# Last layer norm of a decoder layer: residual rows, both expert results and their sum in PSUM for every tile, row sums from ScalarE

## The chip, the cores and the metric

The kernel runs on one core of one Trainium2 chip. The metric is the device time of one execution in microseconds (us). The profile is one execution taken by the hardware profiler. Engines are named PE (TensorE's matmuls), PEld (TensorE's weight loads, which overlap PE), DVE (VectorE), ACT (ScalarE), POOL (GpSimd) and SP (SyncE, which here only issues DMAs).

## What is computed

A decoder layer for 512 prompt rows and 64 sample rows of width 1024: a mixer (differential attention beside a linear recurrence), a first layer norm, a mixture of 32 experts, and a last layer norm. The change touches only the end:

```python
tok = concatenate([xp.reshape(-1, D_MODEL), xs.reshape(-1, D_MODEL)])   # 576 rows
f = _hier_moe(tok, ...)                  # each row: two experts, weighted
xp = _layer_norm(DEEPNORM_ALPHA * xp + f[:n_p].reshape(xp.shape), ln2_g[l], ln2_b[l])
xs = _layer_norm(DEEPNORM_ALPHA * xs + f[n_p:].reshape(xs.shape), ln2_g[l], ln2_b[l])
...
def _layer_norm(x, g, b):
    mu = mean(x); var = mean(square(x - mu))
    return (x - mu) * rsqrt(var + LN_EPS) * g + b
```

All data here is float32.

## The kernel before

The 576 rows are five tiles, t = 0 to 4: four of 128 rows and one of 64. Each engine has one instruction stream, written out by hand; semaphores are the only order between engines, and on an engine nothing overtakes.

The experts come first. SP loads weights, PE multiplies, ACT copies each pair's result (L1354), and POOL scatters it by row into a DRAM table `y_rows` (L655). Behind the last weight load SP issues four loads, all counted on the semaphore `s_ln2`: the residual rows `x` (L473, L474; after the first layer norm they were kept in DRAM) and the norm's gain and shift `lng`, `lnb`, spread over all partitions (L475, L476). So `s_ln2` reaches 64 when the last of these has landed. Then SP waits for the last scatter and issues one gather a tile (L484): `yg[t]` holds, for each row of the tile, both expert results, and `s_yg[t]` tells that they are there.

The last norm, before the change, has two forms:

- Tiles 0 and 1 (`DVE_SUMS = 2`): DVE scales `x` by ALPHA once for both (L1817), then adds the two weighted results in two wide steps a tile (L1845); the second one gives the row sums.
- Tiles 2 to 4: PE multiplies each result by a diagonal matrix of its row weights (`diag`, made by DVE at L1813) and adds both in PSUM (L1131: four matmuls a tile, two results by two halves of 512 columns). DVE makes ALPHA * x + that sum and the row sums in one wide step (L1849).

Then, for every tile: `centre` (L1823, DVE: the negative mean, one column), `gain` (L1830, DVE: (x - mean) * g), on ACT the sum of squares (L1369, `Square` with row sums) and the root (L1371, `Sqrt`), and `close` (L1836 and L1837, DVE: reciprocal, then times it plus b). SP stores the tile after `close` (L490, L492). DVE's order in a turn is sum, centre(t), close(t - 1), gain(t).

Before its first tile PE runs ten matmuls into PSUM bank 7 that nobody reads (L1122), as soon as the diagonals are there. I call them the filling matmuls. Each float32 matmul call over 512 columns is two rows in the profile: ten calls are x20, and twelve calls (three tiles of four) are x24.

Of the kernel before, what the change touches and what calls it, by code (L numbers as in the profile page):

```python
# [21 lines left out]
ALU, ACT, AX = mybir.AluOpType, mybir.ActivationFunctionType, mybir.AxisListType  # L22

P = 128
D, SEQ, NB, SD, PAST, PAGE = 1024, 512, 8, 8, 1024, 128
# [3 lines left out]
NT = (T + P - 1) // P  # L29
KD = D // P  # L30
NH, W = 4, 512
# [21 lines left out]
ALPHA, EPS, LRU_C = 2.0 ** 0.25, 1e-5, 8.0  # L53
# [20 lines left out]
A_MOE = RING * 2 * TILEW  # L74
# [5 lines left out]
A_LN = A_X + NT * D  # L80
A_SM = A_LN + 2 * D
A_END = 53180
DVE_SUMS = 2


def build(nc, A, O):
    es = ExitStack()
    with es:
        def sem(name):
            return es.enter_context(nc.semaphore(name))  # L90

        arena = es.enter_context(nc.sbuf_tensor("arena", [P, A_END], F32))
        ps = es.enter_context(nc.psum_tensor("ps", [P, 8, 512], F32))
# [3 lines left out]
        def area(at, *dims):  # L97
            n = 1
            for d in dims:
                n *= d  # L100
            v = arena[:, at:at + n]
            if len(dims) == 2:
                v = v.rearrange("p (a b) -> p a b", b=dims[1])
            if len(dims) == 3:
                v = v.rearrange("p (a b c) -> p a b c", b=dims[1], c=dims[2])
            return v
# [34 lines left out]
        x = area(A_X, NT, D)  # L141
        A_SPARE = A_X
        assert A_SPARE + TILEW <= A_LN + D
        lng, lnb = area(A_LN, D), area(A_LN + D, D)
# [42 lines left out]
        ysb = [area(at, D) for at in (A_MOE + 2 * D + 6 * P, A_MORE + 2 * D, A_MORE + 3 * D)]  # L187
        assert A_MOE + 2 * D + 6 * P + 2 * W <= A_MORE
        yg = area(0, NT, 2, D)
        diag = area(A_MOE, 2 * NT, P)  # L190
        out2 = area(2 * NT * D, NT, D)
        sqr = area(3 * NT * D, 2, D)
        assert (3 * NT + 2) * D <= A_MOE
# [1 line left out]
        ident = small(P)  # L195
# [17 lines left out]
        wgt = small(2, NT)  # L213
        nhalf = small(NT)
        pw = small(NT)
        ssum, nmean, ssq, rstd2 = [small(NT) for _ in range(4)]
        eps2 = small(1)
# [69 lines left out]
        s_ln2 = sem("ln2_params_in")  # L287
# [11 lines left out]
        s_yi = sem("store_index")  # L299
        s_diag = sem("weights_on_diagonals"); s_yw = sem("rows_weighed")  # L300
        s_yg = [sem(f"y_gathered{i}") for i in range(NT)]
        s_mv2 = sem("ln2_mean"); s_sq2 = sem("ln2_squares")
        s_turn = sem("pool_turns"); s_sturn = sem("sync_turns")
        s_fin = sem("result_ready"); s_res = sem("result_stored")

        def rows(t):
            return P if t < NT - 1 else TS
# [8 lines left out]
        for i in range(NT - 1):  # L316
            n = min(NH, W // ((i + 1) * P))
# [380 lines left out]
        def _(pe):  # L698
            mm, tr = nc.tensor.matmul, nc.tensor.transpose
# [31 lines left out]
            for n, c in enumerate(ORDER[:-1]):  # L731
                if n:
                    pe.wait_ge(s_win[n % 2], 16 * (n // 2 + 1) + (0 if n % 2 else 32))
                if c != V_:
                    for m in range(4):
                        b = bank_free()
                        if n == 0 and m == 0:

                            for h in range(2):
# [9 lines left out]
                                for k in range(KD):  # L749
                                    last = mm(ps[:, b + h, 0:HALF], win[0][:, k, 0:P], xT[:, k, h * HALF:(h + 1) * HALF], start=k == 0, stop=k == KD - 1)  # L750
                        if n == 0 and m == 1:
                            pe.wait_ge(s_win[0], 48)
                        for k in range(KD if n or m else 0):
                            for h in range(2):
                                last = mm(ps[:, b + h, 0:HALF], win[n % 2][:, k, m * P:(m + 1) * P], xT[:, k, h * HALF:(h + 1) * HALF],  # L755
                                          start=k == 0, stop=k == KD - 1)
                        last.then_inc(s_pj, 1)
                        if n == 0 and m == 0:

                            pe.wait_ge(s_par, 16 * 7)  # L760
                            for t in range(4):
                                last = tr(ps[:, 6, t * 40:(t + 1) * 40], rows_in[0:40, t * P:(t + 1) * P], ident[0:40, 0:40])
# [355 lines left out]


            pe.wait_ge(s_diag, 1)  # L1120
            for _ in range(10):
                mm(ps[:, 7, :], ident, diag[:, 0:4, :].rearrange("p a b -> p (a b)"), start=True, stop=True)  # L1122
            for t in range(DVE_SUMS, NT):
                r = rows(t)
                pe.wait_ge(s_yg[t], 16)
                if t >= DVE_SUMS + 2:

                    pe.wait_ge(s_mv2, t - 1)
                for h in range(2):
                    for k in range(2):  # L1130
                        last = mm(ps[0:r, 2 * (t % 2) + h, :], diag[0:r, k * NT + t, 0:r], yg[0:r, t, k, h * W:(h + 1) * W], start=k == 0, stop=k == 1)  # L1131
                last.then_inc(s_yw, 1)


        @block.scalar
        def _(act):
# [226 lines left out]
                    pair(full_rounds(act, slot + 1), slot)  # L1363


            for t in range(NT):
                r = rows(t)
                act.wait_ge(s_mv2, t + 1)
                a.activation(sqr[0:r, t % 2, :], x[0:r, t, :], ACT.Square, bias=nmean[0:r, t:t + 1], accum_out=ssq[0:r, t:t + 1]).then_inc(s_sq2, 1)  # L1369
                act.wait_ge(s_sq2, 2 * t + 1)  # L1370
                a.activation(rstd2[0:r, t:t + 1], ssq[0:r, t:t + 1], ACT.Sqrt, scale=1.0 / D, bias=eps2[0:r, :]).then_inc(s_sq2, 1)  # L1371


        @block.vector
        def _(dve):
# [3 lines left out]
            def link(ins):  # L1379

                cnt[0] += 1
                ins.then_inc(s_ch, 1)
                dve.wait_ge(s_ch, cnt[0])
# [426 lines left out]
            dve.wait_ge(s_y, pairs)  # L1810
            dve.wait_ge(s_xa, pairs + 1)
            for n in range(2 * NT):
                last = v.tensor_scalar(diag[:, n, :], ident, wgt[:, n // NT, n % NT:n % NT + 1], None, ALU.mult)  # L1813
            last.then_inc(s_diag, 1)

            dve.wait_ge(s_ln2, 64)
            link(v.tensor_scalar(x[:, 0:DVE_SUMS, :], x[:, 0:DVE_SUMS, :], ALPHA, None, ALU.mult))  # L1817

            link(v.memset(eps2, EPS))

            def centre(t):
                r = rows(t)
                last = v.tensor_scalar(nmean[0:r, t:t + 1], ssum[0:r, t:t + 1], -1.0 / D, None, ALU.mult)  # L1823
                last.then_inc(s_mv2, 1)

            def gain(t):

                r = rows(t)
                dve.wait_ge(s_mv2, t + 1)
                link(v.scalar_tensor_tensor(out=out2[0:r, t, :], in0=x[0:r, t, :], scalar=nmean[0:r, t:t + 1], in1=lng[0:r, :], op0=ALU.add, op1=ALU.mult))  # L1830

            def close(t):

                r = rows(t)
                dve.wait_ge(s_sq2, 2 * t + 2)
                link(v.reciprocal(rstd2[0:r, t:t + 1], rstd2[0:r, t:t + 1]))  # L1836
                v.scalar_tensor_tensor(out=out2[0:r, t, :], in0=out2[0:r, t, :], scalar=rstd2[0:r, t:t + 1], in1=lnb[0:r, :],  # L1837
                                       op0=ALU.mult, op1=ALU.add).then_inc(s_fin, 1)

            for t in range(NT):  # L1840
                r = rows(t)
                if t < DVE_SUMS:
                    dve.wait_ge(s_yg[t], 16)
                    for k in range(2):
                        link(v.scalar_tensor_tensor(out=x[:, t, :], in0=yg[:, t, k, :], scalar=wgt[:, k, t:t + 1], in1=x[:, t, :],  # L1845
                                                    op0=ALU.mult, op1=ALU.add, accum_out=ssum[:, t:t + 1] if k else None))
                else:
                    dve.wait_ge(s_yw, t - DVE_SUMS + 1)
                    link(v.scalar_tensor_tensor(out=x[0:r, t, :], in0=x[0:r, t, :], scalar=ALPHA,  # L1849
                                                in1=ps[0:r, 2 * (t % 2):2 * (t % 2) + 2, :].rearrange("p a b -> p (a b)"),  # L1850
                                                op0=ALU.mult, op1=ALU.add, accum_out=ssum[0:r, t:t + 1]))
                centre(t)
                if t:
                    close(t - 1)
                gain(t)
            close(NT - 1)


_INS = ['x_prompt', 'x_sample', 'cache_k', 'cache_v', 'state_h', 'state_conv', 'page_table',
# [28 lines left out]
```

## Time and profile before

| | |
|---|---|
| median of 3 runs | 699.65 us (698.48 to 700.14) |
| the profiled execution, its own time | 696.74 us |
| its span (first to last instruction) | 695.1 us |
| PE busy, share of the span | 604.1 us, 87% |
| DVE busy | 267.1 us, 38% |
| ACT busy | 158.5 us, 23% |
| mean granted clock of TensorE | 0.984 of full speed |

The span and the time lie 1.6 us apart: what runs around the first and last instruction. Shares are means over a program of very different stages; the change touches only the last 38 us, so what matters is who waits for whom there. A row of the timeline gives start, duration, engine, line, operation, operands, and in brackets how long the engine was idle before it and what ended that. PEclk in the view by stretches is the clock that TensorE was granted: 1.00 is 2.4 GHz, 0.50 is 1.2 GHz.

### The profile page before, as it was taken

The numbers are of one execution on the slowest core, as the hardware profiler recorded it, in microseconds if no ns is written. First come the engines' busy times: TensorE is split into PE (matmuls) and PEld (weight loads), VectorE is DVE, ScalarE is ACT, GpSimd is POOL, SyncE is SP. The second block draws the span as 40 slices with busy tenths as digits, with TensorE's granted clock in tenths as the row PEclk, the third lists the DMA queues.
The fourth block names the chain that finished last, engine by engine and source line by source line (L and its number), as shares of the span: only waits on it lengthen the run. The fifth ranks groups of instructions, "written<-read, shape, count | busy, mean of one in ns | idle before, by whom it ended". The sixth has DMA issues, their size and how long they took to land.

```text
span 695.1 us, 10925 instructions
## 1 busy us (share of the span) xinstructions
PE 604.1 (87%) x3948; PEld 390.5 (56%) x3948; DVE 267.1 (38%) x566; ACT 158.5 (23%) x321; POOL 104.5 (15%) x189
## 2 busy tenths in 40 slices
PE   6999999997997789899999889898998777777674
PEld 5777677455666577665554546566565443444331
DVE  1562259318555555544735661111011000000267
ACT  2001452125235344341000111111111111111122
POOL 6000000012104343500100012121121111110100
PEclk9999999999999999999999899999999999999997
DMA  9630301328107889950498959999999999999683
GB/s 252 212 104 20 121 1 36 116 91 318 62 1 246 321 295 384 394 196 1 171 425 346 397 223 370 420 415 417 414 416 417 417 419 414 417 417 411 236 300 124
DMA packets 57135, 186.93 MB, mean 269 GB/s; under 512 B 10643, under 2 KB 14739, under 8 KB 48386
## 3 DMA queue, kind: packets, MB, share of 16 engines
q1 hardware_dynamic: 43440, 151.44, 56.4%
q0 software_dynamic: 11328, 29.01, 11.3%
q10 hardware_dynamic: 2322, 5.90, 2.1%
q8 instruction: 27, 0.44, 0.3%
q14 instruction: 18, 0.15, 0.1%
HBM read 176.80 MB, written 18.42 MB: 281 GB/s over the span
## 4 chain that ended last, share of the span: by engine, by line
PE 67%; SPq 12%; DMA 6%; DVE 6%; issue 5%; ACT 3%; ACTq 0%; POOLq 0%; DVEq 0%
PE ps L755 12%; PE ps L1081 10%; PE ps L1005 6%; PE ps L1104 6%; SPq L410 4%; PE ps L804 4%; PE ps L769 4%; PE ps L876 4%; DMA arena<-in_w_down_e_dram 4%; SPq L406 3%; PE ps L888 2%; SPq L407 2%; PE ps L912 2%; PE ps L958 2%; PE ps L1031 2%
## 5 line engine op out<-in xcount | busy, mean ns | idle before, releaser
L1081 PE MATMUL ps<-arena 128*64 128x256 f32 x1088 | 122.5, 380 | 17.8 <-DMA arena<-in_w_up_e_dram 17.0
L1081 PEld LDWEIGHTS ps<-arena 128*64 128x64 f32 x1088 | 87.8, 137 | 57.3 <-DMA arena<-in_w_up_e_dram 18.5
L1802 DVE TENSOR_TENSOR arena<-ps,arena 128x128 f32<-128x128 f32 x34 | 9.9, 291 | 203.9 <-ACT arena L1347 203.9
L755 PE MATMUL ps<-arena 128*128 128x288 f32 x352 | 85.9, 407 | 0.1
L1104 PE MATMUL ps<-arena 128*64 128x512 f32 x272 | 62.1, 597 | 23.2 <-DMA arena<-in_w_down_e_dram 10.9
L755 PEld LDWEIGHTS ps<-arena 128*128 128x128 f32 x352 | 66.7, 190 | 18.8 <-issue 0.5
L1104 PEld LDWEIGHTS ps<-arena 128*64 128x64 f32 x272 | 21.5, 136 | 52.9 <-issue 52.9
L547 POOL DMA_DIRECT2D arena<-in_cache_v_dram x64 | 34.6, 541 | 60.4 <-issue 37.8
L655 POOL DMA_INDIRECT y_rows<-arena x17 | 17.2, 1012 | 171.4 <-ACT arena L1354 154.9
L1005 PE MATMUL ps<-arena 128*128 128x512 f32 x96 | 42.7, 596 | 0.0
L876 PE MATMUL ps<-arena 128*128 128x128 f32 x256 | 36.2, 280 | 2.9 <-ACT arena L1284 2.1
L1354 ACT COPY arena<-ps 128x1024 f32<-128x1024 f32 x17 | 17.2, 1012 | 85.5 <-PE ps L1104 85.5
L804 PE MATMUL ps<-arena 128*128 128x288 f32 x128 | 33.2, 412 | 3.4 <-ACT arena L1211 3.3
L1347 ACT ACTIVATE arena<-ps 128x128 f32<-128x128 f32 x34 | 9.4, 277 | 115.6 <-PE ps L1081 115.6
L876 PEld LDWEIGHTS ps<-arena 128*128 128x128 f32 x256 | 27.6, 140 | 12.9 <-issue 5.6
L804 PEld LDWEIGHTS ps<-arena 128*128 128x128 f32 x128 | 23.7, 190 | 14.4 <-ACT arena L1211 7.6
L1005 PEld LDWEIGHTS ps<-arena 128*128 128x128 f32 x96 | 17.8, 190 | 19.9 <-issue 19.8
L769 PE MATMUL ps<-arena 128*128 128x512 f32 x64 | 28.2, 593 | 0.0
L1284 ACT COPY arena<-ps 128x512 f32<-128x512 f32 x32 | 18.7, 586 | 36.1 <-PE ps L876 36.1
L1569 DVE COPY arena<-ps 128x512 f32<-128x512 f32 x32 | 22.1, 689 | 11.3 <-PE ps L876 11.2
L631 POOL DMA_INDIRECT arena<-x_rows,arena x18 | 18.6, 1032 | 43.7 <-issue 26.3
L556 POOL DMA_DIRECT2D out_k_prompt_dram<-arena x4 | 2.2, 557 | 132.9 <-ACT arena L1202 132.9
(322 smaller groups left out, 772.8 us busy)
## 6 DMA issues: line engine op xcount, KB each, us to landing
arena<-in_w_gate_e_dram SPq DMA_DIRECT2D x34, 1024.0 KB, 16.3
arena<-in_w_up_e_dram SPq DMA_DIRECT2D x34, 1024.0 KB, 23.6
arena<-in_w_down_e_dram SPq DMA_DIRECT2D x34, 1024.0 KB, 24.7
arena<-in_cache_k_dram SPq DMA_DIRECT2D x64, 256.0 KB, 7.7
arena<-in_cache_v_dram POOLq DMA_DIRECT2D x64, 256.0 KB, 6.6
arena<-in_w_in_dram SPq DMA_DIRECT2D x4, 2048.0 KB, 8.4
arena<-in_w_out_dram SPq DMA_DIRECT2D x2, 2048.0 KB, 15.9
x_rows<-arena ACTq DMA_DIRECT2D x8, 512.0 KB, 8.8
```

The lines of the kernel that those rows point to most:

```text
L406: sp.dma_start(arena[:, at:at + GUW // 2], wg[bass.ds(e * D, D), :].rearrange("(p k) f -> p (k f)", p=P)).then_inc(done, 16)
L410: sp.dma_start(area(at, 2, D), wd[bass.ds(e * FE, FE), :].rearrange("(a p) d -> p a d", p=P)).then_inc(done, 16)
L547: q.dma_start(vpages[b % 3][g_], cv[bass.ds(at[g_] * PAGE, PAGE), :]).then_inc(s_vin[b % 3], 16)
L755: last = mm(ps[:, b + h, 0:HALF], win[n % 2][:, k, m * P:(m + 1) * P], xT[:, k, h * HALF:(h + 1) * HALF], start=k == 0, stop=k == KD - 1)
L769: last = mm(ps[:, b, :], xT[:, k, t * P:(t + 1) * P], win[n % 2][:, k, :], start=k == 0, stop=k == KD - 1)
L804: last = mm(ps[:, 5, 0:HALF], win[0][:, k, m * P:(m + 1) * P], xT[:, k, h * HALF:(h + 1) * HALF], start=k == 0, stop=k == KD - 1)
L876: last = tr(ps[:, 3 + g % 2, h * P:(h + 1) * P], kpages[b % 3][g][:, h * P:(h + 1) * P], ident)
L1005: last = mm(ps[:, at + h, :], cat[:, k, t * P:(t + 1) * P], wout[:, k, h * W:(h + 1) * W], start=k == 0, stop=k == KD - 1)
L1081: last = mm(ps[fh * 64:fh * 64 + 64, u, 0:256], xTm[:, k, u * CAP:(u + 1) * CAP], gu[:, :, k, fh * P:(fh + 1) * P], start=k == 0, stop=k = ...
L1104: last = mm(ps[u * 64:u * 64 + 64, 5 + dh, :], hT[u][:, fh * CAP:(fh + 1) * CAP], dn[u][:, fh, dh * W:(dh + 1) * W], start=fh == 0, stop=f ...
L1284: a.copy(kT[:, :, g * P:(g + 1) * P], ps[:, 3, :].rearrange("p (h c) -> p h c", h=NH)).then_inc(s_ktc[0], 1)
L1569: v.tensor_copy(kT[:, :, g * P:(g + 1) * P], ps[:, 4, :].rearrange("p (h c) -> p h c", h=NH)).then_inc(s_ktc[1], 1)
```

## The change

A further diagonal `adiag` holds ALPHA. For every tile PE first multiplies the residual rows by `adiag` into the tile's two PSUM banks (`residual(t)`, two matmul calls), and the two weighted results are added on top (four calls). Tile t uses banks 2 * (t % 4) and the next; tile 4 uses tile 0's banks and waits until ACT has read them (`s_sum`). The residuals of tiles 0 and 1 stand ahead of the filling matmuls, those of tiles 2 and 3 behind the results of tiles 0 and 1, that of tile 4 ahead of its own results. ACT copies each sum from PSUM to `x` with its row sums (`sums`), and `sums(t + 1)` stands ahead of `spread(t)`, the squares and root. DVE loses its sums and the scaling (L1817), and keeps `gain` and `close`.

```diff
--- before.py
+++ after.py
@@ -80,7 +80,6 @@
 A_LN = A_X + NT * D
 A_SM = A_LN + 2 * D
 A_END = 53180
-DVE_SUMS = 2
 
 
 def build(nc, A, O):
@@ -187,7 +186,7 @@
         ysb = [area(at, D) for at in (A_MOE + 2 * D + 6 * P, A_MORE + 2 * D, A_MORE + 3 * D)]
         assert A_MOE + 2 * D + 6 * P + 2 * W <= A_MORE
         yg = area(0, NT, 2, D)
-        diag = area(A_MOE, 2 * NT, P)
+        diag, adiag = area(A_MOE, 2 * NT, P), area(A_MOE + 2 * NT * P, P)
         out2 = area(2 * NT * D, NT, D)
         sqr = area(3 * NT * D, 2, D)
         assert (3 * NT + 2) * D <= A_MOE
@@ -299,7 +298,7 @@
         s_yi = sem("store_index")
         s_diag = sem("weights_on_diagonals"); s_yw = sem("rows_weighed")
         s_yg = [sem(f"y_gathered{i}") for i in range(NT)]
-        s_mv2 = sem("ln2_mean"); s_sq2 = sem("ln2_squares")
+        s_mv2 = sem("ln2_mean"); s_sq2 = sem("ln2_squares"); s_sum = sem("row_sums")
         s_turn = sem("pool_turns"); s_sturn = sem("sync_turns")
         s_fin = sem("result_ready"); s_res = sem("result_stored")
 
@@ -1118,18 +1117,29 @@
 
 
             pe.wait_ge(s_diag, 1)
+            pe.wait_ge(s_ln2, 64)
+
+            def residual(t):
+                r = rows(t)
+                for h in range(2):
+                    mm(ps[0:r, 2 * (t % 4) + h, :], adiag[0:r, 0:r], x[0:r, t, h * W:(h + 1) * W], start=True, stop=False)
+
+            residual(0)
+            residual(1)
             for _ in range(10):
                 mm(ps[:, 7, :], ident, diag[:, 0:4, :].rearrange("p a b -> p (a b)"), start=True, stop=True)
-            for t in range(DVE_SUMS, NT):
+            for t in range(NT):
                 r = rows(t)
                 pe.wait_ge(s_yg[t], 16)
-                if t >= DVE_SUMS + 2:
-
-                    pe.wait_ge(s_mv2, t - 1)
+                if t == NT - 1:
+                    pe.wait_ge(s_sum, 1)
+                    residual(t)
                 for h in range(2):
                     for k in range(2):
-                        last = mm(ps[0:r, 2 * (t % 2) + h, :], diag[0:r, k * NT + t, 0:r], yg[0:r, t, k, h * W:(h + 1) * W], start=k == 0, stop=k == 1)
+                        last = mm(ps[0:r, 2 * (t % 4) + h, :], diag[0:r, k * NT + t, 0:r], yg[0:r, t, k, h * W:(h + 1) * W], start=False, stop=k == 1)
                 last.then_inc(s_yw, 1)
+                if t + 2 < NT - 1:
+                    residual(t + 2)
 
 
         @block.scalar
@@ -1363,12 +1373,29 @@
                     pair(full_rounds(act, slot + 1), slot)
 
 
-            for t in range(NT):
+            def total(t):
+                return ps[0:rows(t), 2 * (t % 4):2 * (t % 4) + 2, :].rearrange("p a b -> p (a b)")
+
+            def sums(t):
+                r = rows(t)
+                act.wait_ge(s_yw, t + 1)
+                a.activation(x[0:r, t, :], total(t), ACT.Copy, accum_out=ssum[0:r, t:t + 1]).then_inc(s_sum, 1)
+
+            def spread(t):
                 r = rows(t)
                 act.wait_ge(s_mv2, t + 1)
+                act.wait_ge(s_sum, t + 1)
                 a.activation(sqr[0:r, t % 2, :], x[0:r, t, :], ACT.Square, bias=nmean[0:r, t:t + 1], accum_out=ssq[0:r, t:t + 1]).then_inc(s_sq2, 1)
-                act.wait_ge(s_sq2, 2 * t + 1)
-                a.activation(rstd2[0:r, t:t + 1], ssq[0:r, t:t + 1], ACT.Sqrt, scale=1.0 / D, bias=eps2[0:r, :]).then_inc(s_sq2, 1)
+                act.wait_ge(s_sq2, 3 * t + 1)
+                a.activation(rstd2[0:r, t:t + 1], ssq[0:r, t:t + 1], ACT.Sqrt, scale=1.0 / D, bias=eps2[0:r, :]).then_inc(s_sq2, 2)
+
+            sums(0)
+            spread(0)
+            sums(1)
+            for t in range(1, NT):
+                if t + 1 < NT:
+                    sums(t + 1)
+                spread(t)
 
 
         @block.vector
@@ -1810,50 +1837,43 @@
             dve.wait_ge(s_y, pairs)
             dve.wait_ge(s_xa, pairs + 1)
             for n in range(2 * NT):
-                last = v.tensor_scalar(diag[:, n, :], ident, wgt[:, n // NT, n % NT:n % NT + 1], None, ALU.mult)
-            last.then_inc(s_diag, 1)
-
+                v.tensor_scalar(diag[:, n, :], ident, wgt[:, n // NT, n % NT:n % NT + 1], None, ALU.mult)
+            v.tensor_scalar(adiag, ident, ALPHA, None, ALU.mult).then_inc(s_diag, 1)
+
+            link(v.memset(eps2, EPS))
             dve.wait_ge(s_ln2, 64)
-            link(v.tensor_scalar(x[:, 0:DVE_SUMS, :], x[:, 0:DVE_SUMS, :], ALPHA, None, ALU.mult))
-
-            link(v.memset(eps2, EPS))
 
             def centre(t):
                 r = rows(t)
-                last = v.tensor_scalar(nmean[0:r, t:t + 1], ssum[0:r, t:t + 1], -1.0 / D, None, ALU.mult)
-                last.then_inc(s_mv2, 1)
+                dve.wait_ge(s_sum, t + 1)
+                v.tensor_scalar(nmean[0:r, t:t + 1], ssum[0:r, t:t + 1], -1.0 / D, None, ALU.mult).then_inc(s_mv2, 1)
 
             def gain(t):
 
                 r = rows(t)
                 dve.wait_ge(s_mv2, t + 1)
-                link(v.scalar_tensor_tensor(out=out2[0:r, t, :], in0=x[0:r, t, :], scalar=nmean[0:r, t:t + 1], in1=lng[0:r, :], op0=ALU.add, op1=ALU.mult))
+                link(v.scalar_tensor_tensor(out=out2[0:r, t, :], in0=x[0:r, t, :],
+                                            scalar=nmean[0:r, t:t + 1], in1=lng[0:r, :], op0=ALU.add, op1=ALU.mult))
 
             def close(t):
 
                 r = rows(t)
-                dve.wait_ge(s_sq2, 2 * t + 2)
+                dve.wait_ge(s_sq2, 3 * t + 3)
                 link(v.reciprocal(rstd2[0:r, t:t + 1], rstd2[0:r, t:t + 1]))
                 v.scalar_tensor_tensor(out=out2[0:r, t, :], in0=out2[0:r, t, :], scalar=rstd2[0:r, t:t + 1], in1=lnb[0:r, :],
                                        op0=ALU.mult, op1=ALU.add).then_inc(s_fin, 1)
 
-            for t in range(NT):
-                r = rows(t)
-                if t < DVE_SUMS:
-                    dve.wait_ge(s_yg[t], 16)
-                    for k in range(2):
-                        link(v.scalar_tensor_tensor(out=x[:, t, :], in0=yg[:, t, k, :], scalar=wgt[:, k, t:t + 1], in1=x[:, t, :],
-                                                    op0=ALU.mult, op1=ALU.add, accum_out=ssum[:, t:t + 1] if k else None))
-                else:
-                    dve.wait_ge(s_yw, t - DVE_SUMS + 1)
-                    link(v.scalar_tensor_tensor(out=x[0:r, t, :], in0=x[0:r, t, :], scalar=ALPHA,
-                                                in1=ps[0:r, 2 * (t % 2):2 * (t % 2) + 2, :].rearrange("p a b -> p (a b)"),
-                                                op0=ALU.mult, op1=ALU.add, accum_out=ssum[0:r, t:t + 1]))
+            for t in range(2):
                 centre(t)
-                if t:
-                    close(t - 1)
                 gain(t)
-            close(NT - 1)
+                if t == 0:
+                    close(0)
+            for t in range(1, NT):
+                if t + 1 < NT:
+                    centre(t + 1)
+                close(t)
+                if t + 1 < NT:
+                    gain(t + 1)
 
 
 _INS = ['x_prompt', 'x_sample', 'cache_k', 'cache_v', 'state_h', 'state_conv', 'page_table',
```

What stands in each engine's program follows, with the semaphores that a row waits for; names of semaphores are those of the code (`weights_on_diagonals` is `s_diag`, `ln2_params_in` is `s_ln2`, `y_gathered2` is `s_yg[2]`, `ln2_mean` is `s_mv2`, `row_sums` is `s_sum`, `rows_weighed` is `s_yw`, `ln2_squares` is `s_sq2`, `dve_chain` is DVE's wait for its own last step). A row with xN counts matmul calls. Line numbers of the changed program are its own.

PE before, from the filling matmuls (L1122) to the end of its program, with the results of tiles 2 to 4 (L1131):

```order
L1122 MATMUL ps<-arena 128x512 [waits weights_on_diagonals]
L1122 MATMUL ps<-arena 128x512 x9
L1131 MATMUL ps<-arena 128x512 [waits y_gathered2]
L1131 MATMUL ps<-arena 128x512 x3
L1131 MATMUL ps<-arena 128x512 [waits y_gathered3]
L1131 MATMUL ps<-arena 128x512 x3
L1131 MATMUL ps<-arena 64x512 [waits ln2_mean,y_gathered4]
L1131 MATMUL ps<-arena 64x512 x3
```

PE now, the same place: the residuals (L1125), the filling matmuls (L1130) and the results (L1139) of tiles 0, 1 and 2:

```order
L1125 MATMUL ps<-arena 128x512 [waits ln2_params_in,weights_on_diagonals]
L1125 MATMUL ps<-arena 128x512 x3
L1130 MATMUL ps<-arena 128x512 x10
L1139 MATMUL ps<-arena 128x512 [waits y_gathered0]
L1139 MATMUL ps<-arena 128x512 x3
L1125 MATMUL ps<-arena 128x512 x2
L1139 MATMUL ps<-arena 128x512 [waits y_gathered1]
L1139 MATMUL ps<-arena 128x512 x3
L1125 MATMUL ps<-arena 128x512 x2
L1139 MATMUL ps<-arena 128x512 [waits y_gathered2]
L1139 MATMUL ps<-arena 128x512 x3
```

The last row of tile 2 is followed by tile 3's four calls, and tile 4's two residual and four result calls end the program. From the filling matmuls on, PE's program had 22 calls and now has 40; its first row now also waits for the four loads behind `s_ln2`.

ACT before, its last rows, tiles 3 and 4 (squares L1369, root L1371):

```order
L1369 ACTIVATE arena<-arena 128x1024 [waits ln2_mean]
L1371 ACTIVATE arena<-arena 128x1 [waits ln2_squares]
L1369 ACTIVATE arena<-arena 64x1024 [waits ln2_mean]
L1371 ACTIVATE arena<-arena 64x1 [waits ln2_squares]
L88 UNCONDITIONAL_BRANCH
```

ACT now, its last rows, with the copy of tile 4's sum (L1382), then squares and root (L1388, L1390) of tiles 3 and 4:

```order
L1382 ACTIVATE arena<-ps 64x1024 [waits rows_weighed]
L1388 ACTIVATE arena<-arena 128x1024 [waits row_sums,ln2_mean]
L1390 ACTIVATE arena<-arena 128x1 [waits ln2_squares]
L1388 ACTIVATE arena<-arena 64x1024 [waits row_sums,ln2_mean]
L1390 ACTIVATE arena<-arena 64x1 [waits ln2_squares]
```

The copy of tile 4, which waits for PE's last matmul, now stands ahead of the squares and root of tile 3.

DVE before, from the sum of tile 4 (L1849) to its last step:

```order
L1849 SCALAR_TENSOR_TENSOR arena<-arena,ps 64x1024 [waits rows_weighed,dve_chain]
L1823 TENSOR_SCALAR arena<-arena 64x1 [waits dve_chain]
L1836 RECIPROCAL arena<-arena 128x1 [waits ln2_squares]
L1837 SCALAR_TENSOR_TENSOR arena<-arena 128x1024 [waits dve_chain]
L1830 SCALAR_TENSOR_TENSOR arena<-arena 64x1024 [waits ln2_mean]
L1836 RECIPROCAL arena<-arena 64x1 [waits ln2_squares,dve_chain]
L1837 SCALAR_TENSOR_TENSOR arena<-arena 64x1024 [waits dve_chain]
```

DVE now, the same place (mean L1849, reciprocal L1862, close L1863, gain L1855):

```order
L1849 TENSOR_SCALAR arena<-arena 64x1 [waits row_sums,dve_chain]
L1862 RECIPROCAL arena<-arena 128x1 [waits ln2_squares]
L1863 SCALAR_TENSOR_TENSOR arena<-arena 128x1024 [waits dve_chain]
L1855 SCALAR_TENSOR_TENSOR arena<-arena 64x1024 [waits ln2_mean]
L1862 RECIPROCAL arena<-arena 64x1 [waits ln2_squares,dve_chain]
L1863 SCALAR_TENSOR_TENSOR arena<-arena 64x1024 [waits dve_chain]
```

The wide sum at the head is gone, and the mean waits for ACT's copy; the rest of the order is as it was.

## Rows read from the trace of the kernel before

**Rows 1.** The page's head, the profiled execution.
```profile
span 695.1 us, 10925 instructions
```

**Rows 2.** Chain of waits, the end: start us, us, what.
```profile
672.97 5.10 PE ps L1131 x8
...
678.17 1.24 DVE arena L1849 x2
...
690.44 1.28 DVE arena L1837
```

**Rows 3.** Timeline, 640 to 696 us, PE, PEld and DVE.
```profile
657.51 2.05 DVE L1813 TENSOR_SCALAR arena<-arena 128x128 f32<-128x128 f32 x10 [4.60 <-PE ps L1104]
...
659.61 8.85 PE L1122 MATMUL ps<-arena 128*128 128x512 f32 x20 [2.23 <-DVE arena L1813]
...
660.57 0.19 PEld L1122 LDWEIGHTS ps<-arena 128*128 128x128 f32 x1 [0.24 <-issue]
661.00 0.19 PEld L1122 LDWEIGHTS ps<-arena 128*128 128x128 f32 x1 [0.24 <-issue]
...
662.12 1.23 DVE L1817 TENSOR_SCALAR arena<-arena 128x2048 f32<-128x2048 f32 x1 [2.57 <-DMA arena<-in_ln_b_dram]
...
672.97 12.09 PE L1131 MATMUL ps<-arena 128*128 128x512 f32 x24 [4.51 <-DMA arena<-y_rows]
...
673.98 0.34 PEld L1131 LDWEIGHTS ps<-arena 128*128 128x128 f32 x1 [0.52 <-issue]
...
674.84 0.34 PEld L1131 LDWEIGHTS ps<-arena 128*128 128x128 f32 x1 [0.52 <-issue]
```

**Rows 4.** SP's line L484, the five gathers: starts, and times to landing.
```profile
L484 SPq DMA_DIRECT2D arena<-y_rows x5: 377/471/783, 662.8 to 665.1; - x5
...
DMA to landing us min/median/max: 5.0/9.2/13.2
```

**Rows 5.** Stretches: us, PE, PEld, DVE, ACT, POOL busy, PEclk, DMA share, GB/s.
```profile
385.60:389.30 3.70, 2.92 (x24) 2.71 (x24) 0.48 (x2) 1.66 (x2) 0.00 (x0) 0.51 0.94 351
389.30:392.40 3.10, 3.10 (x5) 1.52 (x5) 2.59 (x12) 0.00 (x0) 0.00 (x0) 0.50 1.03 423
...
681.40:685.00 3.60, 3.60 (x9) 0.99 (x8) 3.50 (x7) 1.31 (x3) 0.00 (x0) 1.00 0.36 146
685.00:686.00 1.00, 0.06 (x1) 0.00 (x0) 1.00 (x2) 0.22 (x1) 0.00 (x0) 1.00 0.16 61
686.00:695.00 9.00, 0.00 (x0) 0.00 (x0) 5.55 (x9) 1.54 (x3) 0.00 (x0) 0.50 0.40 139
```
**Rows 6.** The same view, two further stretches.
```profile
673.00:675.70 2.70, 2.70 (x4) 1.15 (x5) 2.59 (x6) 1.38 (x3) 0.00 (x0) 0.50 1.07 350
...
406.00:409.50 3.50, 3.50 (x6) 1.40 (x5) 2.81 (x16) 0.00 (x0) 1.15 (x1) 0.52 0.89 322
```

**Rows 7.** Timeline, ACT and DVE: the copy from PSUM, then the end.
```profile
657.54 1.01 ACT L1354 COPY arena<-ps 128x1024 f32<-128x1024 f32 x1 [5.38 <-PE ps L1104]
...
687.57 0.14 DVE L1836 RECIPROCAL arena<-arena 128x1 f32<-128x1 f32 x1
687.67 1.15 ACT L1369 ACTIVATE arena<-arena 64x1024 f32<-64x1024 f32 x1 [2.45 <-DVE arena L1823]
687.75 1.28 DVE L1837 SCALAR_TENSOR_TENSOR arena<-arena 128x1024 f32<-128x1024 f32 x1
...
688.95 1.27 DVE L1830 SCALAR_TENSOR_TENSOR arena<-arena 64x1024 f32<-64x1024 f32 x1
688.95 0.29 ACT L1371 ACTIVATE arena<-arena 64x1 f32<-64x1 f32 x1
690.25 0.15 DVE L1836 RECIPROCAL arena<-arena 64x1 f32<-64x1 f32 x1
```

**Rows 8.** Groups by line, 660 to 696 us: busy us, mean ns | idle before.
```profile
L1845 DVE SCALAR_TENSOR_TENSOR arena<-arena 128x1024 f32<-128x1024 f32 x4 | 5.1, 1285 | 4.5 <-DMA arena<-y_rows 4.4
...
L1849 DVE SCALAR_TENSOR_TENSOR arena<-arena,ps 128x1024 f32<-128x1024 f32 (+1 forms) x3 | 3.7, 1217 | 0.8 <-PE ps L1131 0.7
```

## The prediction

> **What bounds the kernel now.** I read the chain of waits from its end first. It runs back from the last `close` over DVE's wide steps to tile 2's first results on PE, and from there to the gathers [rows 2]: PE takes 5.10 us for tile 2 from 672.97 on, and then DVE alone sets the pace, with sum, `close` and `gain` in turn. The reader is to see that L1849 is on that chain and that the end lies 3.4 us behind the last `close` (690.44 + 1.28 = 691.72, against a span of 695.1 [rows 1, 2]).
>
> Second, the timeline of the same stretch [rows 3], for what PE does before its first tile. Its filling matmuls begin at 659.61, when the diagonals are done, and end at 668.46; then it waits 4.51 us for a gather. So they cost nothing now. DVE meanwhile waits until 662.12 for the shift `lnb`, the last of the four loads on `s_ln2`. PE does not wait for these loads. Two rows of weight loads in a row give PE's pitch at full clock, 661.00 - 660.57 = 0.43 us for each of the two rows of a matmul call; the 20 filling rows took 8.85, which is 20 x 0.43 and 0.25 for the start and end of the pipeline. PE ends at 672.97 + 12.09 = 685.06, 10.0 us ahead of the end of the span.
>
> Third, the gathers [rows 4]: the last one is issued at 665.1 and lands after 13.2, at 678.3.
>
> Fourth, the clock by stretches [rows 5, 6]: after PE's 4.51 us wait it is 0.50 from 673.0 to 675.7, and rows come 0.86 apart (674.84 - 673.98) [rows 3].
>
> **The change: what it removes.** DVE loses the scaling, 1.2 us [rows 3], four wide steps of tiles 0 and 1, 5.1, and three of tiles 2 to 4, 3.7 [rows 8]: 10.0 us, most of which set the end. That this shortens the time takes a PE that delivers sums early enough.
>
> **What it adds to PE.** From the filling matmuls on there are 40 calls where there were 22: 80 rows in place of 44, so 36 x 0.43 = 15.5 us more on an engine that had 4.5 us of idle time there. And they start later. The first residual now waits for `s_ln2`, at 662.12, as DVE did; the diagonals, with one more step of 2.05 / 10 = 0.2 us for `adiag`, are ready at about 659.8 and are covered by that wait by 2.3 us (without this cover the step would cost its 0.2). Behind the waiting residual, on PE, stand the filling matmuls and all five tiles. Nothing can pass.
>
> The queue then runs without a gap. 8 rows of residuals and 20 filling rows end, at full clock, at 662.12 + 28 x 0.43 = 674.2; the gather of tile 0 has landed by then, at 662.8 + 5.0 = 667.8 [rows 4], where DVE before waited 4.4 us for it [rows 8]. Tile 0's results end 8 rows later, tile 1's come after 4 rows of residual and so on; the gathers are all there at 678.3, before tile 1's results start at about 680. So no tile waits for a DMA, and the wait of tile 4's residual for ACT's first copy is over some 10 us before PE gets there. PE's end is 662.12 + 80 x 0.43 + 0.25 = 696.8 at full clock.
>
> **The clock at the start.** PE's idle time before its first row grows from 2.23 us [rows 3], after which the rows were at 0.43 at once, to 662.12 - (659.61 - 2.23) = 4.7 us. The nearest row is the 4.51 us wait, after which 2.7 us ran at half clock and so lost half of that, 1.35; another stretch at 0.52 lasted 3.5 us and lost 1.7 [rows 6]; the longest, 385.6 to 392.4, is 6.8 us [rows 5] and would lose 3.4. I take 1.5, with 0 and 3.4 as the ends. PE's end is then 698.3, and that is 13.2 us later than before.
>
> **What follows PE's end.** Steps from [rows 7] but for the first: 0.10 to start after PE (672.97 + 5.10 = 678.07, DVE at 678.17 [rows 2]); ACT's copy with row sums; then, because of ACT's order, squares and root of tile 3 (1.28 from start to start, and 0.29); 0.05 to DVE; reciprocal 0.18, `close` of tile 3 1.20, `gain` of tile 4 1.30, reciprocal 0.19, `close` of tile 4 1.28; and 3.4 to the end. ACT's squares of tile 4 run beside DVE's steps. The copy with row sums is not in the trace: the plain copy of 1024 columns from PSUM took 1.01, the squares with row sums 1.28 from start to start; I take 1.2, ends 1.0 and 1.3. The sum is 0.10 + 1.2 + 1.57 + 0.05 + 0.18 + 1.20 + 1.30 + 0.19 + 1.28 + 3.4 = 10.5, against 10.0 before.
>
> The Trainium skill, page "ScalarE: Activation LUTs", section "What ACT_TABLE_LOAD costs", gives an ACTIVATE without operands in memory 186 ns and 0.833 ns a column; an estimate by that page is 1.04 us for this copy, and with it the sum would be 0.2 shorter.
>
> For tiles 0 to 3 ACT has 1.2 + 1.57 = 2.8 us of work a tile, DVE some 3.1 (mean, `close`, `gain`), PE 12 or 8 rows, 5.2 or 3.4 us. Both stay hidden under PE. If PE were twice as fast they would set the pace. SP's and POOL's orders are as before; stores of tiles 0 to 3 leave before the end.
>
> **The sum.** PE's end 698.3 and 10.5 behind it give 708.8, against the span of 695.1 [rows 1]: 13.7 us more. The profiled execution's own time is 696.74, so 710.4 for one like it; the median of the runs is 699.65, 2.9 above, and with the same 13.7 the time is 713.3. Within 0.2% is about what a measurement of this kernel can tell from no change.
>
> **Rivals.**
>
> 1. *The clock falls again in tile 4.* Its rows work on 64 x 64 operands. Before, PE's rows of this form ran at 1.00 from 681.4 to 685.0, and the clock fell at 686.0, 4.6 us after they began [rows 5]. Now they are 12 rows, 5.2 us: if the fall comes as late, the last 0.6 us of work are at half clock, +0.6; if it comes right behind the eight rows that ran before, +1.7: 715.0. For it: at 385.6 the clock stands at 0.51 with PE busy 2.92 of 3.70 us [rows 5], so a busy PE alone does not hold it. Against: no such fall came within 3.6 us. The Trainium skill, page "TensorE: Matmul & The Clock Gate", section on the HAM clock gate, says that activity releases the throttle and idleness brings it back; by that rule a PE without a gap would keep 2.4 GHz through tile 4, and the sum would stand as it is. The row at 385.6 goes against it as far as narrow work is concerned.
>
> 2. *No fall at the start.* The 2.23 us wait before speaks for it, the 4.51 us wait against. 1.5 less: 711.8.
>
> 3. *The clock stays low* through residuals and filling rows: 28 x 0.43 = 12.0 us more, 1.5 of it counted: 723.8. Against it: full clock was back after 2.7 us of work at 673.0.
>
> 4. *PE's queue is hidden, and DVE's 10.0 us come back* (faster). Then the last gather sets the end: 678.3, eight rows and 0.25 are 682.0, with 10.5 behind it 692.5: 2.6 us less, 697.0. It needs residuals and filling rows out of the way when the gathers land; the turning point against the time before is a PE end of 684.6, and so rows at 0.26 us in place of 0.43. For it is only that PE was not on the chain before 672.97; against it is every full-clock row of these matmuls. Somewhere between, at rows of about 0.26, lies no change.
>
> **Chances and range.** Forecast 0.68, with its own range 711.9 to 714.5 (the copy's ends, 0.7 us for the loads' landing, and the spread of the runs before, 698.48 to 700.14); rival 1 0.16; rival 2 0.08; rival 3 0.03; rival 4 0.03; no change 0.02. Slower holds 0.95. From 711.0, below rival 2, to 716.0, above rival 1 with the longest start, nearly all but 0.15 is held; rival 3 and 4 are left out.
>
> **What would show it.** In the profile after: PE's first residual at about 662, with idle time ended by the shift's load; PE without a gap to about 698; tile 0's results at about 675.7 although its gather landed near 668; ACT waiting for PE and DVE for ACT at every tile; the chain of waits on PE from 662 on, and on DVE only for three wide steps at the end. Rows at 0.43, but for a few at 0.86 at the start; in tile 4 the clock. The prediction is wrong if PE shows a gap before tile 0 or between tiles, if residual rows have another pitch, or if the loads land much earlier than 662.

## The result, and the profile after

The changed kernel takes 713.39 us (median of 4 runs, 712.39 to 714.45), the kernel before 699.89 (4 runs beside it, 698.48 to 700.98). The ratio is 1.0197, with a 95% interval of 1.0176 to 1.0218: 13.5 us slower, where 13.7 were forecast.

The spans of the two profiled executions, 712.8 and 695.1, differ by 17.7, which is more. A part of that is not the change's: in the execution after, the last expert's matmuls ended 3.6 us later (PE's first row behind them starts at 665.80 after 4.83 us idle, so at 660.97; before, 659.61 - 2.23 = 657.38 [rows 3]). The experts' program is the same in both, and among the variants below, with that same program, this moment lies between 657.42 and 660.58. So I compare stretches from there, from PE's last expert row to the end of the span, which I call the tail: 37.7 us before, 51.8 after. All runs below are given by it too. A tail is read from one profiled execution, a time is the median of several.

The chain of waits of the changed kernel, its end (start us, us, what), answers to [rows 2]:

```profile
647.86 17.81 DMA arena<-in_ln_b_dram
...
665.80 5.75 PE ps L1125 x8
671.54 8.58 PE ps L1130 x20
680.13 3.43 PE ps L1139 x8
683.56 1.72 PE ps L1125 x4
685.28 3.43 PE ps L1139 x8
688.71 1.72 PE ps L1125 x4
690.43 6.87 PE ps L1139 x16
697.29 1.86 PE ps L1125 x4
699.15 3.45 PE ps L1139 x8
...
705.48 1.28 DVE arena L1863
706.76 1.20 DVE arena L1855
...
708.18 1.28 DVE arena L1863
```

Before, PE stood on this chain for 5.1 us and DVE's steps followed. Now the chain begins with the load of the shift, runs through every one of PE's 80 rows, 36.8 us without a gap, and comes to DVE for three wide steps at the end. The filling matmuls (L1130), free before, are 8.58 us of it.

The timeline of the same execution shows who waits:

```profile
663.06 0.22 DVE L1841 TENSOR_SCALAR arena<-arena 128x128 f32<-128x128 f32 x1
...
665.80 5.75 PE L1125 MATMUL ps<-arena 128*128 128x512 f32 x8 [4.83 <-DMA arena<-in_ln_b_dram]
...
683.60 1.02 ACT L1382 ACTIVATE arena<-ps 128x1024 f32<-128x1024 f32 x1 [21.46 <-PE ps L1139]
...
684.85 0.15 DVE L1849 TENSOR_SCALAR arena<-arena 128x1 f32<-128x1 f32 x1 [21.56 <-ACT arena L1382]
...
702.62 1.02 ACT L1382 ACTIVATE arena<-ps 64x1024 f32<-64x1024 f32 x1 [2.66 <-PE ps L1139]
...
703.64 1.13 ACT L1388 ACTIVATE arena<-arena 128x1024 f32<-128x1024 f32 x1
```

DVE and ACT stand idle for 21.5 us until tile 0's sum is there, and ACT waits for PE again before tile 4. The last two rows of ACT also give the cost of the new copy: 1.02 us to the start of what follows.

By stretches (us, PE, PEld, DVE, ACT, POOL busy, PEclk, DMA share, GB/s), answering to [rows 5, 6]:

```profile
665.80:670.00 4.20, 4.20 (x5) 1.82 (x6) 0.00 (x0) 0.00 (x0) 0.00 (x0) 0.50 0.52 183
...
671.60:702.60 31.00, 30.99 (x72) 12.54 (x70) 9.85 (x14) 10.12 (x18) 0.00 (x0) 1.00 0.39 143
697.20:702.60 5.40, 5.39 (x13) 1.52 (x12) 4.76 (x6) 2.54 (x5) 0.00 (x0) 1.00 0.30 121
```

PE runs its first rows at 1.2 GHz until 670.0, and then at 2.4 GHz to its end. DVE is busy 9.85 of 31.0 us and ACT 10.12: both have room beside PE here.

### The profile page after: what moved, and what is told of

The parts are those of the page before. It is cut to its first block, busy times and chain, and to the rows that moved or that the text cites. A ratio compares the mean times of both kernels' runs of the same rounds, so it can differ in the third digit from the quotient of the medians.

```text
span 712.8 us, 11006 instructions
## 1 busy us (share of the span) xinstructions
PE 622.4 (87%) x3984; PEld 399.2 (56%) x3984; DVE 257.4 (36%) x554; ACT 163.6 (23%) x331; POOL 104.6 (15%) x189
## 4 chain that ended last, share of the span: by engine, by line
PE 63%; SPq 20%; issue 4%; DVE 4%; DMA 4%; ACT 3%; ACTq 0%; DVEq 0%; POOLq 0%
PE ps L754 12%; SPq L409 7%; SPq L405 6%; PE ps L1080 6%; PE ps L1004 6%; SPq L406 4%; PE ps L803 4%; PE ps L768 4%; PE ps L875 4%; PE ps L1103 3%; DMA arena<-in_ln_b_dram 2%; PE ps L1139 2%; PE ps L887 2%; PE ps L911 2%; PE ps L957 2%
## 5 line engine op out<-in xcount | busy, mean ns | idle before, releaser
L1080 PE MATMUL ps<-arena 128*64 128x256 f32 x1088 | 122.5, 380 | 17.7 <-DMA arena<-in_w_up_e_dram 16.9
L1103 PEld LDWEIGHTS ps<-arena 128*64 128x64 f32 x272 | 21.5, 136 | 52.8 <-issue 52.8
L875 PE MATMUL ps<-arena 128*128 128x128 f32 x256 | 36.2, 280 | 2.9 <-ACT arena L1294 2.1
L1294 ACT COPY arena<-ps 128x512 f32<-128x512 f32 x32 | 18.7, 585 | 36.2 <-PE ps L875 36.2
L887 PE MATMUL ps<-arena 128*32 128x384 f32 x192 | 17.1, 489 | 5.6 <-issue 4.6
```

The lines of the kernel that those rows point to most:

```text
L875: last = tr(ps[:, 3 + g % 2, h * P:(h + 1) * P], kpages[b % 3][g][:, h * P:(h + 1) * P], ident)
L887: last = mm(ps[32 * h:32 * h + 32, c, 0:384], qcur[:, h, :], kT[:, h, c * 384:(c + 1) * 384], start=True, stop=True)
L1080: last = mm(ps[fh * 64:fh * 64 + 64, u, 0:256], xTm[:, k, u * CAP:(u + 1) * CAP], gu[:, :, k, fh * P:(fh + 1) * P], start=k == 0, stop=k = ...
L1103: last = mm(ps[u * 64:u * 64 + 64, 5 + dh, :], hT[u][:, fh * CAP:(fh + 1) * CAP], dn[u][:, fh, dh * W:(dh + 1) * W], start=fh == 0, stop=f ...
```

## The experiments

Theory A: PE's queue, from the landing of the shift on, sets the end, and what stands behind it is a fixed 10 us. Theory B, the main rival: ACT's added copies, and their order, set the pace. Theory C: the longer idle time ahead of PE's first row, and the clock behind it, are most of the loss. Each run is timed beside the kernel before on its own chip. The first four experiments share one chip (before: 699.38), the last three another (before: 699.10). The ratio is the one on record, not exactly the quotient of the two medians.

| kernel | median us (runs) | ratio to before, 95% | tail us |
|---|---|---|---|
| before | 699.89 (4) | | 37.7 |
| changed | 713.39 (4) | 1.0197 (1.0176 to 1.0218) | 51.8 |
| without filling calls | 705.06 (7) | 1.0078 (1.0057 to 1.0099) | 43.9 |
| filling calls first | 710.47 (4) | 1.0143 (1.0104 to 1.0182) | 48.9 |
| ACT's order tile by tile | 712.00 (4) | 1.0165 (1.0129 to 1.0200) | 50.4 |
| ACT's copy twice | 713.61 (4) | 1.0203 (1.0164 to 1.0242) | 52.1 |
| PE kept running ahead of its wait | 710.68 (4) | 1.0165 (1.0143 to 1.0188) | 49.7 |
| few filling calls, first, and ACT's order | 703.25 (4) | 1.0064 (1.0041 to 1.0087) | 42.1 |
| split: DVE sums tiles 0 and 1, PE the rest | 696.95 (12) | 0.9965 (0.9953 to 0.9977) | 35.3 |

**Without the filling calls.**

```diff
-            for _ in range(10):
-                mm(ps[:, 7, :], ident, diag[:, 0:4, :].rearrange("p a b -> p (a b)"), start=True, stop=True)
```

> The changed kernel without its ten filling matmul calls, whose product nobody reads. Theory A (PE's queue from the landing of the shift on sets the end): 20 rows of 0.43 us go, so PE ends 8.6 us earlier and tile 0's results start right behind the residuals, at about the time its gather lands: 713.4 - 8.6 = 704.8, still 5 above the kernel before. Theory B (ACT's added copies and their order set the pace): PE is not the bound, so about 713, within 1 us.

Measured: 705.06, and a tail 7.9 us shorter. PE's timeline:

```profile
662.00 5.18 PE L1125 MATMUL ps<-arena 128*128 128x512 f32 x8 [3.38 <-DMA arena<-in_ln_b_dram]
669.53 3.70 PE L1137 MATMUL ps<-arena 128*128 128x512 f32 x8 [2.35 <-DMA arena<-y_rows]
...
688.66 3.59 PE L1137 MATMUL ps<-arena 64*64 64x512 f32 x8
```

Tile 0's results now wait 2.35 us for its gather, so the gather and not the queue sets their start. That 7.9 came back even so has a second reason: in this execution the shift landed 3.38 us behind the last expert row, not 4.83, and the first eight rows took 5.18 and not 5.75, together 2.0 us. So 8.6 + 2.0 - 2.35, less 0.3 for the start of tile 0's rows behind a wait (3.70 against 3.43), gives the 7.9; this run does not measure the 8.6 by itself. From tile 0 on the queue runs without a gap again. Theory B, by which PE is not the bound, falls: ACT's program was not touched.

**The filling calls ahead of the wait for the loads.**

```diff
             pe.wait_ge(s_diag, 1)
-            pe.wait_ge(s_ln2, 64)
+            for _ in range(10):
+                mm(ps[:, 7, :], ident, diag[:, 0:4, :].rearrange("p a b -> p (a b)"), start=True, stop=True)
+            pe.wait_ge(s_ln2, 64)
...
-            for _ in range(10):
-                mm(ps[:, 7, :], ident, diag[:, 0:4, :].rearrange("p a b -> p (a b)"), start=True, stop=True)
```

> The changed kernel with the ten filling calls moved ahead of the wait for the four loads. Theory A: PE starts when the diagonals are ready, 2.5 us earlier, and its clock does not fall (2.1 us lost in the changed kernel's profile): 4.6 us less, 708.8. Theory B: unchanged, 713. Theory C (the longer idle time before PE's first row, with the clock behind it, is most of the loss): all of that is gone, 13.5 us less some queue, below 704.

Measured: 710.47, and 2.9 us of the tail in place of 4.6. PE's row and the stretch at its start:

```profile
662.48 10.38 PE L1121 MATMUL ps<-arena 128*128 128x512 f32 x20 [2.37 <-DVE arena L1841]
```

```profile
662.40:666.50 4.10, 4.02 (x6) 1.89 (x7) 0.04 (x2) 0.00 (x0) 0.88 (x1) 0.61 0.19 72
```

The idle time is 2.37 in place of 4.83, which is the 2.5 us of the expectation. The clock fell all the same: the 20 rows took 10.38, not 8.85 as before [rows 3]. So this part of the expectation missed, by a loss of 1.5 us that I had put at none. Theory C falls even so: PE's idle time is nearly that of the kernel before (2.37 against 2.23) and the clock's loss is 1.5, and yet the time is 11 us above the kernel before on the same chip (710.47 against 699.38). The filling calls still stand ahead of the residuals and cost their time there.

**ACT's order, tile by tile.**

```diff
-            sums(0)
-            spread(0)
-            sums(1)
-            for t in range(1, NT):
-                if t + 1 < NT:
-                    sums(t + 1)
-                spread(t)
+            for t in range(NT):
+                sums(t)
+                spread(t)
```

> The changed kernel with ACT's order sums(t), spread(t) for each tile in turn, so that tile 3's squares and root no longer stand behind tile 4's copy. Theory A: PE's end is the same, behind it 1.28 + 0.29 us of ACT leave the path, less 0.2 for the mean of tile 4 that now comes first: 712.0. Theory B: the same step is saved in every tile, 5 x 1.6 = 8 us: 705.

Measured: 712.00, and a tail 1.4 us shorter, as forecast by theory A. DVE's timeline at the end:

```profile
703.39 0.14 DVE L1845 TENSOR_SCALAR arena<-arena 64x1 f32<-64x1 f32 x1 [2.55 <-ACT arena L1382]
703.46 0.14 DVE L1858 RECIPROCAL arena<-arena 128x1 f32<-128x1 f32 x1
703.64 1.28 DVE L1859 SCALAR_TENSOR_TENSOR arena<-arena 128x1024 f32<-128x1024 f32 x1
```

The reciprocal of tile 3 no longer waits for its root; it follows tile 4's mean at once. The step is saved once, at the end, and not in every tile. By time alone the intervals of this run and of the changed kernel overlap. What tells them apart is the stretch from PE's last row to the end of the span: 712.8 - 702.6 = 10.2 us in the changed kernel and 711.0 - 702.1 = 8.9 here.

**ACT's copy made twice.**

```diff
+                a.activation(yg[0:r, t, 0, :], total(t), ACT.Copy)
                 a.activation(x[0:r, t, :], total(t), ACT.Copy, accum_out=ssum[0:r, t:t + 1]).then_inc(s_sum, 1)
```

> The changed kernel with ACT's copy from PSUM made twice for each tile (the first one to a place nobody reads). Theory A: ACT has some 2 us of slack a tile under PE, so only the last tile's copy shows: 1.0 us more, 714.4. Theory B: five copies more on the path, 5 us: 718.4.

Measured: 713.61, not to be told from the changed kernel, and far from 718.4. The tail is 0.3 longer. In this execution PE's first eight rows took 5.18 us in place of 5.75; with that the copy's own cost is 0.3 + 0.57 = 0.9. ACT's timeline at tile 4:

```profile
700.41 1.02 ACT L1382 ACTIVATE arena<-ps 64x1024 f32<-64x1024 f32 x1 [1.75 <-PE ps L1139]
701.33 1.01 ACT L1383 ACTIVATE arena<-ps 64x1024 f32<-64x1024 f32 x1
```

With a copy more in every tile ACT still waits 1.75 us for PE before the last one, and the second copy starts 0.92 behind the first. That is the price, once.

**PE kept running ahead of its wait**, to measure the clock's part by itself:

```diff
+            for _ in range(21):
+                mm(ps[:, 7, 0:P], ident, ident, start=True, stop=True)
             pe.wait_ge(s_diag, 1)
             pe.wait_ge(s_ln2, 64)
```

> The changed kernel with 21 more calls of 128 columns (whose product nobody reads) on PE before its wait for the diagonals, in time in which it was idle. Theory A: the queue starts at the same moment, but at full clock: its first eight rows take 3.7 us in place of 5.2 to 5.8: 711.6. If the low clock is no part of the loss: 713.4 as before; if it is a large part of it: below 709.

Measured: 710.68, and a tail 2.1 us shorter. PE's timeline:

```profile
659.97 4.96 PE L1120 MATMUL ps<-arena 128*128 128x128 f32 x42
664.78 3.67 PE L1127 MATMUL ps<-arena 128*128 128x512 f32 x8
```

The first eight rows take 3.67 us where they took 5.75. They start 4.74 us behind the last expert row, as in the changed kernel (4.83). The clock's part of the change's cost is 2.1 us in this pair of executions.

**Few filling calls, ahead of the wait, with ACT's order of above** (three in place of ten; the diffs of the second and third experiment otherwise).

> The changed kernel without seven of the ten filling calls, with the other three ahead of the wait for the loads, and with ACT's order of the run before (sums, then squares, tile by tile). Theory A: the gains without filling calls (8.3 us) and of ACT's order (1.4 us) add up, since one is PE's queue and the other lies behind it: 703.7. It is still 4 us above the kernel before, because residuals and results of all five tiles, 60 rows of 0.43 us, are 25.8 us on one engine. If they don't add up, theory A's picture of one queue and a fixed tail is wrong.

Measured: 703.25; the two gains add up. PE's timeline, and the clock at its start:

```profile
659.79 2.84 PE L1121 MATMUL ps<-arena 128*128 128x512 f32 x6 [2.37 <-DVE arena L1837]
662.47 3.60 PE L1127 MATMUL ps<-arena 128*128 128x512 f32 x8
667.91 3.70 PE L1139 MATMUL ps<-arena 128*128 128x512 f32 x8 [1.84 <-DMA arena<-y_rows]
```

```profile
659.70:662.50 2.80, 2.71 (x7) 1.28 (x8) 0.04 (x2) 0.00 (x0) 0.88 (x1) 1.00 0.28 107
```

Here the same idle time of 2.37 us left the clock at 1.00. Both gains that were tried without taking work off PE's five tiles are in this run, and it is still 4 us slower than the kernel before. More residuals could stand in the 1.84 us in which PE waits for tile 0's gather; that was not tried.

**Split between the engines.** Tiles 0 and 1 as in the kernel before; for tiles 2 to 4 residual and results on PE, copied by ACT. The residuals fill the time in which PE waited. The parts of the diff below are from PE, ACT and DVE, in this order; tile 4's sum lies in banks 4 and 7 here.

```diff
             pe.wait_ge(s_diag, 1)
+            for _ in range(3):
+                mm(ps[:, 7, :], ident, diag[:, 0:4, :].rearrange("p a b -> p (a b)"), start=True, stop=True)
             pe.wait_ge(s_ln2, 64)
...
-            residual(0)
-            residual(1)
-            for _ in range(10):
+            residual(2)
+            residual(3)
+            for _ in range(5):
                 mm(ps[:, 7, :], ident, diag[:, 0:4, :].rearrange("p a b -> p (a b)"), start=True, stop=True)
-            for t in range(NT):
+            residual(4)
+            for t in range(DVE_SUMS, NT):
...
+            for t in range(NT):
+                if t >= DVE_SUMS:
+                    sums(t)
+                spread(t)
...
+            for t in range(NT):
+                if t < DVE_SUMS:
+                    dve.wait_ge(s_yg[t], 16)
+                    for k in range(2):
+                        link(v.scalar_tensor_tensor(out=x[:, t, :], in0=yg[:, t, k, :], scalar=wgt[:, k, t:t + 1], in1=x[:, t, :],
+                                                    op0=ALU.mult, op1=ALU.add, accum_out=ssum[:, t:t + 1] if k else None))
+                if t == NT - 1:
+                    close(t - 1)
+                centre(t)
+                if 0 < t < NT - 1:
+                    close(t - 1)
                 gain(t)
...
+            close(NT - 1)
```

> Tiles 0 and 1 summed by DVE as in the kernel before; for tiles 2 to 4 PE sums residual rows and results and ACT copies with row sums; all three residuals and eight filling calls stand in PE's idle time before tile 2's gather, and ACT makes sums and squares of one tile in turn. Theory A: PE has then only what it has time for before that gather, and its results end as in the kernel before; DVE loses its three sums of 1.2 us there. By the rows: tile 4's results at 683.6 in the frame of the kernel before, its last close at about 689 in place of 691.7: 2.5 us less than the kernel before, 697.2. Theory B (ACT's copies set the pace): three copies of 1.2 us on the path in place of DVE's sums, no faster than before, 700 or more.

Measured: 696.95 over 12 runs, 0.35% below the kernel before (0.23 to 0.47%), and below the changed kernel by 16 us. The tail is 35.3, 2.4 shorter than before. Its chain of waits:

```profile
666.50 9.37 DMA arena<-y_rows
...
675.91 7.38 PE ps L1141 x16
...
683.32 1.12 ACT arena L1382 x2
...
684.79 1.28 DVE arena L1863
686.08 1.21 DVE arena L1855
...
687.51 1.28 DVE arena L1863
...
688.88 1.25 ACT arena L1389 x2
...
690.80 1.28 DVE arena L1863
```

The chain comes from a gather again, as before. PE is on it for two tiles, without a residual row and at full clock (16 rows in 7.38; the granted clock is 1.00 to its end), and DVE's wide sums of tiles 2 to 4 are gone from it. In the frame of the kernel before, 2.7 us earlier, tile 4's results end at 684.2 (forecast 683.6) and the last `close` at 689.4 (forecast about 689). Theory B's 700 or more did not come.

## Why the prediction was right

Its range and sign held, and so did its steps; two terms were off by a few tenths in opposite directions. The tails grew by 14.1 us where 13.7 were forecast: 0.1 more at PE's start, 0.6 more for the clock, 0.3 less behind PE's end. The medians lie 13.5 apart. That this comes so near 13.7 is luck in part: the clock's loss alone moved by 0.7 us from one execution to another, and the four runs of each kernel spread over 2 us and more.

- **PE's start.** Forecast: at the landing of the shift, after 4.7 us idle. Shown: 4.83, ended by that load. `adiag` was ready at 663.28, 2.5 us earlier; its 0.22 us are covered.
- **The queue without a gap.** Forecast: 80 rows, 36.2 us with the start of the pipeline and the clock. Shown: 665.80 to 702.60, 36.8. The run without filling calls shows that rows taken out of that queue bring its end forward, until a gather is waited for.
- **The clock at the start.** This term was too small: 1.5 was taken, 5.75 - 3.67 = 2.1 measured, with the run that kept PE running to show it. It lies within the ends given, 0 and 3.4; other executions had 5.18 and 5.86 for the same rows. The wait and the fall behind it came as forecast; only the size was off.
- **What follows PE's end.** Forecast 10.5, shown 712.8 - 702.6 = 10.2. The copy with row sums takes 1.02 to the next start, not 1.2; the lower end given was 1.0. The order of ACT, priced at 1.57 less what the mean then costs, gave 1.4 back.
- **ACT and DVE hidden.** Shown by the second copy: it costs 0.9 once, not five times. Of the signs named, ACT waiting for PE came at every tile; DVE waited for ACT's copy at four of five, since at tile 3 its own wide steps ended later.
- **Rival 1**, the clock in tile 4, did not come: 1.00 through 5.4 us of 64 x 64 rows. The rule named there from the Trainium skill, page "TensorE: Matmul & The Clock Gate", section on the HAM clock gate, that activity releases the throttle, agrees with this stretch. What spoke for the rival was weaker than the prediction had it: the fall at 686.0 came behind PE's last row (685.06), and at 385.6 PE was not busy throughout but had gaps of 0.52 and 0.67 us.
- **Rival 2**, no fall at the start, did not come in the changed kernel's profile, nor in the three runs that start PE in the same way (without filling calls, ACT's order, copy twice). **Rival 3**, a low clock to the end of the filling rows, did not either: full speed was back at 670.0.
- **Rival 4**, DVE's 10 us coming back, did not come. The split run, which takes rows off PE again and leaves DVE the sums of tiles 0 and 1, ended 2.4 us below the kernel before.

What stays open: the split run changes several things at once (residuals on PE, ACT's copies, the filling calls, the last `close`), and no run tells their shares apart.

## What to carry to other kernels

Here, work moved to another engine paid only as far as it went into time in which that engine waited: PE had 4.5 us of it before its first gather, and was given 15.5. Look at what already stands in that engine's program between its new first wait and its first useful result; the filling matmuls, free before, were 8.6 us of the chain once a later wait stood ahead of them and a queue behind them, and without them the tail was 7.9 shorter. A split, as much as fits ahead of the gather, beat both extremes, the kernel before by 0.35%.

## What was not expected of the hardware

The same idle time of PE, 2.37 us, was followed by a low clock in one execution (0.61 from 662.4 to 666.5, filling calls first) and by full clock in two others (1.00 from 659.7 to 662.5, few filling calls; six rows in 2.84 us, split). PE's program up to these rows is the same in all three. So what a short wait cost in clock, here 1.5 us or nothing, is not fixed by PE's order up to there; what decides it stays open.
